# Modulation step 4 moves from the first layer's fourth attention group to the last layer's Fourier joint, in place of zero products

**Profiler page.** One profiled execution on the slowest core, in us unless ns is written; L12 is line 12 of the kernel. 1 busy time (PEld: TensorE's weight loads), 2 busy tenths in 40 slices (PEclk: granted clock), 3 DMA queues, 4 the chain that ended last, 5 costly groups with the idle time before them and its releaser, 6 DMA issues.

```text
span 2409.5 us, 28833 instructions
## 1 busy us (share of the span) xinstructions
PE 2231.6 (93%) x12202; PEld 1481.7 (61%) x12202; DVE 1115.7 (46%) x1677; ACT 837.7 (35%) x1210; POOL 46.6 (2%) x76
## 2 busy tenths in 40 slices
PE   9999999889887998999887879999999999999998
PEld 5865773324232686722231217889988888888887
DVE  5545551102010666401010107768877677657755
ACT  4336321001000445200000005544755455546544
POOL 0022000000000011000000000000000000000000
PEclk9999899999999999999999999999999999999999
DMA  8275379999999551599999996445354454455442
GB/s 350 105 310 245 124 286 428 428 428 428 427 428 427 232 205 60 215 423 427 428 428 428 428 426 266 181 168 216 123 210 179 159 204 182 159 193 202 161 166 88
DMA packets 66384, 660.65 MB, mean 274 GB/s; under 512 B 7313, under 2 KB 10385, under 8 KB 20945
## 3 DMA queue, kind: packets, MB, share of 16 engines
q1 hardware_dynamic: 66256, 658.82, 67.1%
HBM read 657.75 MB, written 1.05 MB: 273 GB/s over the span
## 4 chain that ended last, share of the span: by engine, by line
PE 71%; DMA 21%; DVE 4%; ACT 3%; issue 1%; SPq 0%; DVEq 0%; ACTq 0%
PE ps L901 20%; PE ps L1349 13%; PE ps L902 10%; DMA ring<-in_exp_up 9%; PE ps L871 5%; PE ps L872 5%; PE ps L873 5%; DMA ring<-in_exp_gate 4%; DMA ring_top<-in_exp_up 4%; DMA ring_top<-in_exp_down 2%; DMA ring<-in_exp_down 2%; PE ps L1342 2%; PE ps L923 1%; PE ps L1092 1%; PE ps L1548 1%
## 5 line engine op out<-in xcount | busy, mean ns | idle before, releaser
L1349 PE MATMUL ps<-ring,arena 128*32 128x512 f32 (+1 forms) x1168 | 262.5, 595 | 50.9 <-DMA ring<-in_exp_up 27.8
L901 PE MATMUL ps<-h_buf_r,ring_r 128*128 128x512 f32 x832 | 295.3, 400 | 2.9 <-DVE h_buf_r L713 2.9
L2637 DVE TENSOR_TENSOR h_buf<-h_buf,ps 128x512 f32<-128x512 f32 (+1 forms) x32 | 21.9, 684 | 495.0 <-PE ps L1349 495.0
L1349 PE MATMUL ps<-ring_top,arena 128*64 128x512 f32 (+1 forms) x848 | 190.0, 595 | 33.6 <-DMA ring_top<-in_exp_up 18.8
L1349 PEld LDWEIGHTS ps<-ring,arena 128*32 128x32 f32 (+1 forms) x1168 | 72.1, 123 | 236.6 <-issue 146.3
L902 PE MATMUL ps<-h_buf_r,ring_r 128*128 128x256 f32 x768 | 215.5, 281 | 0.0
L901 PE MATMUL ps<-h_buf_r,ring_top_r 128*128 128x512 f32 x576 | 203.5, 398 | 1.5 <-DVE h_buf_r L713 1.5
L459 DVE TENSOR_TENSOR ring_r<-ring,ring_r 128x2048 fp32r<-128x2048 f32 (+3 forms) x82 | 168.8, 2097 | 43.6 <-ACT ring_r L451 43.5
L901 PEld LDWEIGHTS ps<-h_buf_r,ring_r 128*128 128x128 f32 x832 | 157.0, 189 | 41.7 <-issue 3.1
L902 PE MATMUL ps<-h_buf_r,ring_top_r 128*128 128x256 f32 x640 | 179.2, 280 | 0.0
L2649 DVE COPY arena<-ps 32x512 f32<-32x512 f32 x48 | 33.1, 689 | 268.8 <-PE ps L1349 263.3
(11 more groups left out here) (367 smaller groups left out, 4233.1 us busy)
## 6 DMA issues: line engine op xcount, KB each, us to landing
ring<-in_exp_gate SPq DMA_DIRECT2D x40, 2048.0 KB, 26.6
ring<-in_exp_down SPq DMA_DIRECT2D x33, 2048.0 KB, 29.6
ring<-in_exp_up SPq DMA_DIRECT2D x32, 2048.0 KB, 30.5
ring_top<-in_exp_up SPq DMA_DIRECT2D x29, 2048.0 KB, 29.4
ring_top<-in_exp_down SPq DMA_DIRECT2D x27, 2048.0 KB, 29.4
ring<-in_ffn_w SPq DMA_DIRECT2D x48, 1024.0 KB, 6.8
ring_top<-in_exp_gate SPq DMA_DIRECT2D x23, 2048.0 KB, 29.8
ring_top<-in_ffn_w SPq DMA_DIRECT2D x40, 1024.0 KB, 6.8
```

Source lines behind the costliest of these rows:

```text
L901: release(pe.matmul(ps[:, bank, :], w[0][:, lo:lo + P], both, start=start, stop=False, skip_group_check=True))
L1349: mm = pe.matmul(out, stationary, slot(c)[:, at:at + 512], start=start, stop=stop)
```

**Old kernel.**

| what | before |
|---|---|
| median of 3 runs | 2404.83 us |
| the profiled execution's own time | 2411.4 us |
| its span in the trace | 2409.5 us |
| TensorE busy | 2231.6 us (93%) |
| TensorE weight load busy | 1481.7 us (61%) |
| VectorE (DVE) busy | 1115.7 us (46%) |
| ScalarE (ACT) busy | 837.7 us (35%) |
| DMA | 660.65 MB, mean 274 GB/s |
| chain that ended last | PE 71%, DMA 21%, DVE 4%, ACT 3%, issue 1% |

**Reference program.**

```python
def first_block(x, c, ctx, c_ctx, ada_w, ada_b, ...):
    s_c, s_cc = jax.nn.silu(c), jax.nn.silu(c_ctx)
    for l in range(DEPTH):                                   # DEPTH = 2
        mod = (s_c @ ada_w[l] + ada_b[l])[:, None, :]        # ada_w[l]: 1024 x 6144
        mod_c = (s_cc @ ada_w[l] + ada_b[l])[None, None, :]
        sh1, sc1, g1, sh2, sc2, g2 = jnp.split(mod, 6, axis=-1)
        ...
        hx = rms_norm(x, norm1_g[l]) * (1.0 + sc1) + sh1
        y_lat, y_ctx = token_mixers(hx, hc, ...)  # gating, Fourier, attention C, attention D, w_out
        x = x + g1 * y_lat
        x = x + g2 * expert_choice_ffn(rms_norm(x, norm2_g[l]) * (1.0 + sc2) + sh2, ...)
        ...                                                  # the same for the context, first layer only
    return x
```

**Change tried.** Step 4 leaves the first layer. Its weights are now loaded between `w_in` and `w_out` of the last layer, its 64 products stand where the 26 zero products stood, its transposes follow the token part of the Fourier mixer, and ACT and DVE read it there. The order of turns becomes 1, 2, 3, 5, 4. Of the eight pieces in attention D of the first layer, step 3's four are left; they move from units 1 to 4 to units 2, 5, 8 and 11, and its transposes from unit 6 to unit 13. The number of products of the modulation and the bytes loaded stay the same.

```diff
-ADA_UNITS = (1, 2, 3, 4, 8, 9, 10, 11)
+ADA_UNITS = (2, 5, 8, 11)
+ADA_TURN = {1: 1, 2: 2, 3: 3, 5: 4, 4: 5}
@@ the order of the loads (the same in the queue's program)
-            if l == 0:
-                for step in range(1, 5):
-                    stream(("ada", step), *[PLAIN] * 4)
+            for step in range(1, 4) if l == 0 else (4,):
+                stream(("ada", step), *[PLAIN] * 4)
             stream(("w_out", l), HALVED, HALVED)
@@ TensorE, fourier_tokens
                 if l:
-                    stay_busy(7, 26)
+                    ada_products(4)
                 pe.wait_ge(sem("att_loaded"), 16 + before("att_loaded", l))
@@ TensorE, attention_d
                     if l == 0 and u in ADA_UNITS:
                         i = ADA_UNITS.index(u)
-                        ada_products(3 + i // 4, (i % 4,))
-                    if l == 0 and u in (6, 13):
-                        ada_turn(3 if u == 6 else 4)
+                        ada_products(3, (i,))
+                    if l == 0 and u == 13:
+                        ada_turn(3)
@@ TensorE, the sequence
                 fourier_tokens(l)
+                if l:
+                    ada_turn(4)
                 attention_c(l)
@@ ACT, attention_d (DVE the same at units 7 and 14, now 14 alone)
-                    if l == 0 and u in (5, 12):
-                        ada_group(3 if u == 5 else 4)
+                    if l == 0 and u == 12:
+                        ada_group(3)
@@ ACT, the sequence (DVE the same behind read_fourier)
                     halve_lead(act, chunk_at["w_out", l])
                 read_fourier_uv(l)
+                if l:
+                    ada_group(4)
                 attention_c(l)
```

More of the change, by code:

```diff
@@ L573, in _ @@
                 load(n + 4, "w_in", KT * GROUP)
-                if l == 0:
-                    for step in range(1, 5):
-                        ada(step)
+                for step in range(1, 4) if l == 0 else (4,):
+                    ada(step)
                 for i in range(2):
@@ L916, in ada_products @@
                     pe.wait_ge(sem("cond_ready"), 2)
-                    pe.wait_ge(sem("ada_mod"), step + 1)
+                    pe.wait_ge(sem("ada_mod"), ADA_TURN[step] + 1)
                 for k in (2 * i + half for i in pieces for half in range(2)):
@@ L951, in ada_turn @@
             def ada_turn(step):
-                pe.wait_ge(sem("ada_rows"), step + 2)
+                pe.wait_ge(sem("ada_rows"), ADA_TURN[step] + 2)
                 for b in range(4):
@@ L1211, in shift_logits @@
             def shift_logits(l):
-                if l == 0:
-                    pe.wait_ge(sem("ada_mod"), 6)
+                pe.wait_ge(sem("ada_mod"), 5 if l == 0 else 7)
                 for s in range(2 if l == 0 else 1):
@@ L1305, in gather_half @@
                     if l == half == s == 0 and pair == 3:
-                        pe.wait_ge(sem("ada_mod"), 7)
+                        pe.wait_ge(sem("ada_mod"), 6)
                     if s:
@@ L2230, in ada_group @@
                 l, i = divmod(step, 3)
-                dve.wait_ge(sem("ada_turned"), step + 2)
+                dve.wait_ge(sem("ada_turned"), ADA_TURN[step] + 2)
                 turned = ps[:, 7, :].rearrange("p (b j s) -> p j b s", b=4, j=4)[:, :, :, 0:2]
@@ L2239, in ada_group @@
                 ins.then_inc(sem("ada_mod"), 1)
-                dve.wait_ge(sem("ada_mod"), step + 2)
+                dve.wait_ge(sem("ada_mod"), ADA_TURN[step] + 2)
             def first_ada(half):
@@ L2438, in attention_d @@
                 for u in range(len(todo)):
-                    if l == 0 and u in (7, 14):
-                        ada_group(3 if u == 7 else 4)
+                    if l == 0 and u == 14:
+                        ada_group(3)
                     if l == 0 and u in (3, 5, 7):
@@ L3144, in ada_pieces @@
         for l in range(LAYERS):
-            for i in range(3):
+            for i in range(3) if l == 0 else (0, 2, 1):
                 w = a["ada_w"][l][:, 2048 * i:2048 * i + 2048]
```

**Outcome.** The edit hardly moved the run time (+0.21%).

The changed kernel takes 2411.23 us (median of 18 runs, 2406.36 to 2415.93), the kernel before 2405.93 us in the same comparison (18 runs, 2399.12 to 2412.6). The ratio is 1.0021, 95% interval 1.0012 to 1.0029: slower by 5 us, between 2.9 and 7.0.

The account below looks back on a forecast made before the run. TensorE and its chain with ACT and DVE were taken to bound both places of the change. About 5.7 us saved in the first layer less 5.3 us lost in the last gave 0.4 us saved: 2404.0 us, within 2397 to 2410.

Parts of the forecast that it names:

- 5.7 us gained in the first layer: First layer, attention D: 2.5 us in the first half, 2.5 in the second, about 0.7 for the turn at unit 6.
- 5.3 us lost in the last one: Last layer's Fourier joint: 1.4 us longer products, about 0.9 transposes and reads, about 3 from a later table.
- Slower by over 0.2%: Whole kernel: the case of a slowdown above 0.2%, chance 0.16, beside 0.54 within 0.2% and 0.30 faster.
- the table's wait: Last layer's Fourier joint: the wait of 2.56 us for the table grows, about 3 us more reaching the path.
- what attention D saves: First layer: about 5.7 us, passing through in full because the experts' stream starts when merge releases w_out.
- the way to the other side: Every removed piece pays in full, clock no longer falls (8 us saved), table no later (2 us lost): 2398.5 us; faster: 0.30.
- Two chunks stand before the table: Last layer's DMA queue: last modulation and first w_out chunk, 4.9 us more at 428 GB/s, about 3 reaching the path.
- The products cost 1.4 us more than the zeros, transposes and reads about 0.9: Last layer: 64 products of 7.05 us replace 5.61 us of zeros; transposes and reads come behind the token part.
- ACT's halving of the w_out chunk: Last layer: starts some 4 us later and hides under the longer products.
- saves 3.2 us in its first half: First layer, attention D: two of four pieces go, counted 2.5 us with ACT busy 12.59 of 16; unit 6 turn about 0.7.
- The second half saves 2.5 us: First layer, attention D: unit 9's piece worth nothing; unit 10's, 3.42 us at clock 0.72, counted as 2.5 us.
- the ring's prefetch ahead of the experts: First layer's DMA: doesn't change, since it waits on w_out in either order; no size given.

**Why the prediction was wrong.**

The change made the kernel 5 us slower (2411.23 us beside 2405.93, ratio 1.0021 with 1.0012 to 1.0029). I had forecast 2404.0 us within 2397 to 2410, from 5.7 us gained in the first layer and 5.3 us lost in the last one. The traces have 2.5 gained (up to merge, the step behind attention D) and 8.0 lost. The signs and places were right, the two sums were not: 3.2 us of the miss lie in the first layer, 2.7 us in the last one. Slower by over 0.2%, as it came out (0.21%), was the case I had thought the least likely. The steps that failed are the table's wait (3 us reckoned, 4.3 measured), the clock behind it (not reckoned, 1.55 us), and what attention D saves (5.7 us reckoned, 2.5 measured). (The stated figures are also a few tenths off their own terms: 2404.8 - 0.4 is 2404.4, and the way to the other side gives 2398.8, not 2398.5.)

**The main cause is the 8 MB that now load in the last layer just ahead of the Fourier tables.** The four 2 MB chunks of step 4 take the ring slots in which the first w_out chunk used to be loaded early, at 851 us. That chunk is now issued at 880 us, beside the step's last chunk, and the table, issued when the projections end at 886 us, waits behind 4 MB. It lands after 6.9 us in place of 2.6. With the same 64 products and nothing loaded, the stretch from the table's issue to the first load behind attention D takes 67.5 us; with the same loads, and the old 26 products of zeros instead of the 64, 73.1 us, of which 1.0 us are stand-in products that only that run has; before 66.0 us, with the change 74.0 us. The step put into the last layer in addition to the old kernel gives the ratio 1.0040; the new first layer with the step left out of the last one, 0.9985.

1. *Two chunks stand before the table, 4.9 us more, of which about 3 reach the path.* The queue was seen rightly; the size wasn't. 4.3 us reached it (6.86 - 2.56). I had the queue's rate, but assumed slack that isn't there: TensorE was already waiting for the table before the change, 0.5 us. The Trainium skill, page "DMA: Bandwidth & Descriptors", section "Queues, rings and completion order", says that each DMA engine consumes the descriptors of a ring in ring order. The trace agrees: the 128 KB table lands just behind the w_out chunk issued before it (ACT starts on the chunk at 892.9 us, TensorE on the table at 893.1).

2. *Not in the sum: the clock.* TensorE idles 4.8 us before the channel products, and its granted clock in them is 0.54, about 1.2 of its 2.4 GHz, so they take 3.54 us in place of 1.99. With 20 products of zeros run into that gap the table came just as late (6.87 us), and the channel products took 1.99 us at a clock of 1.00. This term, 1.55 us, belongs to the late table. I had read a clock of 0.72 in the first layer from the profile and counted it there, and didn't ask what a longer wait would do to it here. The Trainium skill, page "TensorE: Matmul & The Clock Gate", section "What's actually happening", names two levels, 1.2 GHz for an idle array and 2.4 GHz for a busy one; the kernel with the zeros (1.00) and the one without (0.54) agree.

3. *The products cost 1.4 us more than the zeros, transposes and reads about 0.9.* 7.09 - 5.61 = 1.5, and 0.64 for the transposes (0.44) and a token part 0.2 us longer. About right. ACT's halving of the w_out chunk (its splitting into two fp32r parts) did start later, and hid under the longer products as forecast: DVE's part of it ends at 901.0 us, the token part at 907.4. So 4.3 + 1.55 + 1.5 + 0.64 = 8.0 us.

4. *Attention D of the first layer saves 3.2 us in its first half.* Up to the start of the w_out halving (ACT's, at 237.88 and 236.76 us) it saved 1.5 us. Two things stand in the way. ACT's work isn't evenly spread: squares, a square root and three table loads of 1.28 us lie on the chain between 215 and 227 us, and ACT, which I had seen busy 12.59 of 16 us, is now busy 15.84 of them, so that TensorE waits for it 1.67 us up to 227.5 us. And behind that wait the granted clock is 0.54 from 228.3 to 231.5 us, where three groups of products take 0.86, 1.60 and 1.60 us. In three of the six traces with four pieces the same wait is followed by a clock of 1.00. There these groups take 0.66, 0.93 and 0.91 us, and the first half takes 35.1 us, beside 38.2 before: 3.1 us saved, nearly the 3.2 that I had forecast. So the cost of the pieces was about right, and the clock behind the new wait, 1.56 us, was missing. Why it fell in three executions and not in the others isn't shown.

5. *The second half saves 2.5 us, since a piece at the low clock goes.* From the start of the halving to merge it saved 1.0 us in this pair. The piece that took 3.42 us before took 1.85 us in another execution of the same first layer, and after the change the piece that is left takes 2.52 us: the low clock wasn't the piece's own, and what is gone with one piece comes back on what stands behind the next wait. Over all traces the second half takes 22.2 and 20.6 us with eight pieces and 20.2 to 21.7, mean 21.2, with four, so that on average it saved next to nothing. Both halves and the turn before them took 60.4 and 58.8 us with eight pieces, and 55.3 to 58.4, mean 57.1, in six with four: 2.5 us on average, nearly all of it in the first half. So the 2.5 us for the second half is the term of the first layer's sum that was furthest off.

6. *What attention D saves passes through in full, and the ring's prefetch ahead of the experts doesn't change.* Right. The queue waits for the same release of w_out in both kernels, 322.42 and 318.71 us, and the first layer's half alone gives 0.9985. What the last layer loses passes through as well (1.0040 alone): its expert stream runs at 427 to 428 GB/s and can't make up a later start.

The rescue is not one exchange in the queue. With the tables ahead of the w_out chunk, and ACT reading the channel part's result before it halves that chunk, the channel products were back at 1.97 us, but the w_out chunk landed 11.7 us after its issue and its halving by ACT and DVE ended the chain at 905.7 us: 1.8 us regained of 5.8, ratio 1.0006 (0.9995 to 1.0017). DVE's halving stayed ahead of its read there; moving it too wasn't tried.

Open: the products without their loads gave 0.9972, some 6 us less than that run's stretches account for, so that the cause is shown by stretches of the last layer, and by the whole time only in its sign. And in the pair of traces the first layer's gain up to the first expert load is 4.1 us, since merge was 1.6 us faster too (its 32 router products 4.05 us in place of 5.73); the step added to the old kernel had merge just as fast with the old first layer (60.7 us beside 62.3 and 60.7), so I take that as chance of the clock and not as a gain. That isn't shown: over all eight traces the stretch from the turn before attention D to the first expert load is 3.9 us shorter with four pieces (mean 117.3 us beside 121.1), which would leave 4.1 us of loss. The medians can't decide between that and 5.5 us.

**What to carry to other kernels.**

Filler products take nothing but time on an idle engine; real work in their place brings its loads, and these take slots and a turn in the queue. Before moving a weight load, list what is issued just behind it and which slots it takes from the chunks after it: the small table that the path waits for paid 4.3 us here for 4 MB ahead of it. And a wait that grew on TensorE was paid twice, once as the wait (4.3 us) and once as the clock of the products behind it (1.55 us); where work is taken off TensorE, the same has to be asked of the waits that open there.

**What the runs showed of the hardware.**

A gap of 4.8 us in TensorE's work was enough to bring the granted clock to 0.54 for the following 3.5 us, and 4.5 us of zero products in it kept it at 1.00. Before the change the wait for the same table left 0.5 us idle before the channel products (890.00 to 892.70: 2.19 us busy of 2.70), and they took 1.99 us. A gap of 1.67 us in attention D of the first layer was followed by a granted clock of 0.53 to 0.59 in three executions and of 1.00 in three others. Executions of one kernel differ by more than this change is worth: 18 runs of the kernel before span 13.5 us.
